# Query blocks every sixth slot, first-tile heads singly, and a gather ring that grows in three steps

## The diff under test

Query block 4 is computed before the slots, behind block 1, and the other eleven stand before slots 4, 10, 16, ... 64. All eight heads of the first tile are scored and routed one at a time (before: four singly, then two pairs), their scores at slots 5, 17, ... 65; the late work starts at slot 67 instead of 57, and the transposes of the other tokens' rows at slot 100 instead of 90. The ring has 7 places up to slot 43, 9 from slot 44 and 11 from slot 68; before, it had 7 up to slot 57 and then 11.

```diff
--- before.py
+++ after.py
@@ -155,7 +155,7 @@
 
         WSLOT = DC * 512
         NW = 2
-        NEAR_ROWS, ALL_ROWS, MORE_FROM = 7, 11, 58
+        ALL_ROWS, RING = 11, ((0, 7), (44, 9), (68, 11))
         RESIDUAL = 278
         HEAD = PTOP
         ROUNDS = sum(SLOTS)
@@ -412,22 +412,22 @@
 
         FILL = {"start": 1, "T2": 2, "turned": (1, 1), "select": (2, 2), "softmax": (2, 3), "next": (1, 0)}
         slots = [(t, s) for t in range(3) for s in range(SLOTS[t])]
-        units = [(0, h, 1) for h in range(4)] + [(t, h, 2) for t in range(3) for h in range(0, SLOTS[t] // HEAD, 2) if (t, h) > (0, 2)]
+        units = [(0, h, 1) for h in range(PH)] + [(t, h, 2) for t in range(1, 3) for h in range(0, SLOTS[t] // HEAD, 2)]
         first_slot = [sum(SLOTS[0:t]) + HEAD * h for t, h, _ in units]
         CONV_FILL = (7, 1)
         SUB_ORDER = (0, 2, 1, 3)
-        BLOCKS_FIRST = (2, 3, 0, 1)
-        BLOCK_AT = {1: 4, 4: 5, 9: 6, 13: 7, 18: 8, 23: 9, 28: 10, 33: 11, 38: 12, 43: 13, 48: 14, 53: 15}
-        SCORE_AT = {5: 2, 14: 3, 34: 4, 54: 5}
-        LATE = list(range(57, 57 + 2 * 15, 2))
-        H2_COPY, H2_REST = 60, 90
+        BLOCKS_FIRST = (2, 3, 0, 1, 4)
+        BLOCK_AT = {4 + 6 * n: 5 + n for n in range(11)}
+        SCORE_AT = {5 + 12 * n: 2 + n for n in range(6)}
+        LATE = list(range(67, 67 + 2 * 15, 2))
+        H2_COPY, H2_REST = 60, 100
         ROUTE_STEPS = 16
-        SCORED = [0, 0] + [next(j for j, n in SCORE_AT.items() if n == unit) + 2 for unit in (2, 3, 4, 5)] + [LATE[k] + 2 for k in range(4, 9)]
+        SCORED = [0, 0] + [j + 2 for j in SCORE_AT] + [LATE[k] + 2 for k in range(4, 9)]
         ROUTE_PLAN, ROUTED_AT = [], [0]
         left = ROUTE_STEPS
         for i in range(ROUNDS):
             n, unit = 0, len(ROUTED_AT)
-            while unit < len(units) and i >= SCORED[unit] and n < (2 if units[unit][2] == 1 else 1):
+            while unit < len(units) and i >= SCORED[unit] and n < (2 if unit < 4 else 1):
                 n, left = n + 1, left - 1
                 if not left:
                     ROUTED_AT.append(i)
@@ -438,7 +438,7 @@
 
         home, turn, before = [], [], []
         for i in range(ROUNDS):
-            n = NEAR_ROWS if i < MORE_FROM else ALL_ROWS
+            n = [rows for first, rows in RING if first <= i][-1]
             held = home[-n + 1:] if i else []
             free_rows = [at for at in range(n) if at not in held]
             home.append(next((at for at in free_rows if at not in home), free_rows[0]))
@@ -912,7 +912,7 @@
                     pe.matmul(b[:, :], g2sel[:, s * P:(s + 1) * P], adaG[:, half, :], start=True, stop=False)
                     A.close(pe.matmul(b[:, :], ones[0:1, :], biasG[:, half * 512:(half + 1) * 512], start=False, stop=True))
                 elif k < 8:
-                    score_unit(k + 2)
+                    score_unit(k + 4)
                 elif k == 8:
                     b = A.open(pe)
                     for r in range(4):
```

## The computation

```python
def block_fn(hb):
    q = (hb @ w_q).reshape(PEER_BLOCK, PEER_HEADS, 2, PEER_QDIM // 2).astype(jnp.float32)
    s = jnp.einsum('thpd,phkd->thpk', q, sub_keys.astype(jnp.float32))
    s1, i1 = lax.top_k(s[:, :, 0], PEER_TOPK)
    s2, i2 = lax.top_k(s[:, :, 1], PEER_TOPK)
    cand = (s1[..., :, None] + s2[..., None, :]).reshape(PEER_BLOCK, PEER_HEADS, PEER_TOPK * PEER_TOPK)
    cidx = (i1[..., :, None] * PEER_KEYS + i2[..., None, :]).reshape(PEER_BLOCK, PEER_HEADS, PEER_TOPK * PEER_TOPK)
    top_s, top_pos = lax.top_k(cand, PEER_TOPK)
    e = jnp.take_along_axis(cidx, top_pos, axis=-1)
    g = jax.nn.softmax(top_s, axis=-1)
    act = jax.nn.gelu(jnp.einsum('thkd,td->thk', u_tab[e], hb).astype(jnp.float32))
    return jnp.einsum('thk,thkd->td', (g * act).astype(hb.dtype), v_tab[e])
```

## Where the time went without the edit

| | |
|---|---|
| median of 3 runs | 1126.34 us (1126.26 to 1126.61) |
| the profiled execution's own time | 1125.66 us |
| its span in the trace | 1123.9 us |
| PE, DVE, ACT, POOL busy | 87%, 64%, 35%, 27% |
| first gather of the slots | 374.22 us |
| share of the chain that ended last | PE 45%, DMA 41%, DVE 8%, ACT 4% |
| slices 18 to 39 of 40 (from about 478 us) | 418 to 422 GB/s |

### Profiler output for the unedited kernel

How to read it: one execution, slowest core, us unless ns; L and a number is a source line. 1 busy time by engine, 2 the same in 40 slices (tenths; PEclk the granted TensorE clock), 3 DMA queues, 4 the chain that set the end, 5 groups by cost and what they waited for, 6 DMA issues and landing times.

```text
span 1123.9 us, 11349 instructions
## 1 busy us (share of the span) xinstructions
PE 974.5 (87%) x3389; PEld 498.1 (44%) x3389; DVE 722.9 (64%) x1766; ACT 394.6 (35%) x1134; POOL 301.9 (27%) x330
## 2 busy tenths in 40 slices
PE   6898889999999899999998877777887777887787
PEld 3446766676677655555453322222222222222222
DVE  2357466888654877476888888886454444544544
ACT  2111223222411355344455344344333333333332
POOL 0111001002000233334444333333333333333330
PEclk9999999999999999999999999999999999999999
DMA  9952333769556899999999999999999999999994
GB/s 316 356 210 83 116 116 122 258 218 302 132 189 215 331 360 383 408 420 419 420 419 420 419 420 420 420 422 419 420 420 420 420 420 419 420 421 419 421 420 172
DMA packets 81936, 379.91 MB, mean 338 GB/s; under 512 B 7004, under 2 KB 16472, under 8 KB 45012
## 3 DMA queue, kind: packets, MB, share of 16 engines
q0 software_dynamic: 44736, 312.90, 68.5%
q1 hardware_dynamic: 36966, 66.19, 17.2%
q10 hardware_dynamic: 174, 0.11, 0.0%
HBM read 377.59 MB, written 1.59 MB: 337 GB/s over the span
## 4 chain that ended last, share of the span: by engine, by line
PE 45%; DMA 41%; DVE 8%; ACT 4%; issue 2%; SPq 0%; POOL 0%; DVEq 0%; ACTq 0%; POOLq 0%
DMA big<-peer_uv,oT 35%; PE twoA L580 7%; PE twoD L953 7%; PE twoD L955 7%; PE twoA L893 5%; DMA r<-peer_uv,oT 4%; PE twoD L834 3%; PE twoA L558 2%; DVE big L1854 2%; PE twoA L503 2%; DMA big<-w_in 1%; PE twoD L822 1%; PE twoA L734 1%; ACT big L1303 1%; PE twoA L708 1%
## 5 line engine op out<-in xcount | busy, mean ns | idle before, releaser
L1075 POOL DMA_INDIRECT big<-peer_uv,oT x259 | 244.8, 945 | 489.8 <-PE twoD L955 370.8
L953 PE MATMUL twoD<-big 128*128 128x512 f32 x518 | 284.6, 631 | 102.4 <-ACT big L1303 99.3
L1854 DVE CUSTOM_DVE_ANT_0 big<-big,twoA 128x1024 f32<-128x1024 f32 x145 | 177.1, 1221 | 166.5 <-DMA big<-peer_uv,oT 166.1
L955 PE MATMUL twoD<-big 128*128 128x512 f32 x518 | 265.1, 593 | 0.0
L953 PEld LDWEIGHTS twoD<-big 128*128 128x128 f32 x518 | 82.5, 189 | 279.3 <-ACT big L1303 246.0
L1298 ACT ACTIVATE oT<-oT 128x1 f32<-128x1 f32 x288 | 58.1, 202 | 346.0 <-DVE oT L1854 342.6
L1854 DVE CUSTOM_DVE_ANT_0 big<-big,twoD 128x1024 f32<-128x1024 f32 x114 | 139.0, 1219 | 52.8 <-DMA big<-peer_uv,oT 50.5
L955 PEld LDWEIGHTS twoD<-big 128*128 128x128 f32 x518 | 98.6, 190 | 124.4 <-issue 124.4
L1303 ACT ACTIVATE big<-ctab,oT 128x128 f32<-128x128 f32 x288 | 115.6, 401 | 9.4
L580 PE MATMUL twoA<-hT,big 128*128 128x288 f32 x448 | 116.3, 416 | 0.0
L580 PEld LDWEIGHTS twoA<-hT,big 128*128 128x128 f32 x448 | 85.3, 194 | 28.4 <-issue 5.9
(11 more groups left out here) (351 smaller groups left out, 955.2 us busy)
## 6 DMA issues: line engine op xcount, KB each, us to landing
big<-w_ada SPq DMA_DIRECT2D x12, 2048.0 KB, 8.4
big<-w_in SPq DMA_DIRECT2D x5, 2048.0 KB, 14.1
big<-w_in SPq DMA_DIRECT2D x9, 1024.0 KB, 7.5
big<-peer_w_q SPq DMA_DIRECT2D x3, 2048.0 KB, 8.4
big<-peer_uv,oT POOLq DMA_INDIRECT x259, 22.9
big<-w_out SPq DMA_DIRECT2D x2, 2048.0 KB, 11.5
big<-w_conv_out SPq DMA_DIRECT2D x1, 2048.0 KB
big<-w_attn_out SPq DMA_DIRECT2D x2, 1024.0 KB, 17.6
```

Of the source, the lines that this page charges most:

```text
L953: pe.matmul(acc[0][:, :], diag[j % NDG], row[:, 0:512], start=(s == 0), stop=(s == SLOTS[t] - 1), skip_group_check=True)
L955: mm = pe.matmul(acc[1][:, :], diag[j % NDG], row[:, 512:D], start=(s == 0), stop=(s == SLOTS[t] - 1), skip_group_check=True)
L1075: pool.indirect_dma_start(pairs[home[i]], None, peer_uv, bass.IndirectOffsetOnAxis(ap=eidx[:, t, s:s + 1], axis=0)).then_inc(row_in[home[i ...
L1854: dve.tensor_tensor_reduce(out=row, in0=row, in1=h2tok[t][:, :], scale=1.0, scalar=0.0, op0=ALU.mult, op1=ALU.add, accum_out=dots[:, t, s: ...
```

## Expected

In the first 70 of 288 slots, gather transfers at about 420 GB/s and TensorE's blocks and slots were taken as nearly coinciding limits. 5.5 us recovered minus 2.6 gave 2.9 us gained: 1123.4 us, range 1120.2 to 1126.6.

## Timing with the edit

Run time stayed within half a per cent, up by 0.29%.

| | before | changed |
|---|---|---|
| median | 1126.3 us (1122.74 to 1131.33, 20 runs) | 1128.69 us (1123.76 to 1134.31, 20 runs) |
| ratio | | 1.0029, 95% interval 1.002 to 1.0039 |
| span of the profiled execution | 1123.9 us | 1127.1 us |
| first gather of the slots | 374.22 us | 374.00 us |
| PE, DVE, ACT, POOL busy | 87%, 64%, 35%, 27% | 86%, 65%, 36%, 27% |

The change makes the kernel 0.29% slower, 3.3 us by the ratio. Forecast was 2.9 us faster.

A forecast was written before the change was run, and what follows sets the result against it.

The forecast's parts named there:

- the price of the ring's steps: At slots 44 and 68, where the ring grows, late asks waiting for blocks 11 and 15: 1.3 us lost each, 2.6 together.
- The second of the two: The ask for slot 68, waiting for block 15 at slot 64: said to behave like slot 44's, charged 1.3 us.
- The gain at the start: First 70 slots: blocks spaced by six keep TensorE from falling behind; 5.5 us recovered of 7.9 us of transfer lost.
- Block 4 ahead of the slots: At the first slots: slot 0 about 3 us later, as ScalarE copies block 4 first, but slot 1 earlier.
- After that the transfers are saturated and nothing else moves the end: Behind 463.5 us: transfers stay saturated, so 7.9 us is the most to be won.
- The strongest contrary case in the prediction: Ring steps drain the queue 3 us each, VectorE's routing holds the start's old pace: about 1127 us; no chance of its own.

## Looking back

### Why the prediction was wrong

The prediction said 1123.4 us, 2.9 us faster, as the difference of 5.5 us recovered in the first slots and 2.6 us lost where the ring of gather buffers grows. Measured were 1128.7 against 1126.3 us, ratio 1.0029 (1.002 to 1.0039).

**The main cause of the measured outcome** is the place of the ring's two steps. The ask for slot 44 waits until query block 11, at slot 40, has been computed, 9.03 us after the ask before it, and that for slot 68 waits for block 15, at slot 64, 15.17 us after the one before. In each the queued gathers run out, and the transfer rate, on which this stage depends, falls from 420 to 25 GB/s in its lowest microsecond in the first and to 0 in the second. In slices of 4.5 us the rate falls short by 3.4 and 4.4 us of transfer. With the two steps moved 3 and 5 slots later, and nothing else, the idle time of the asking engine ahead of the two asks shrank from 8.09 and 14.23 us to 2.94 each, 7.7 us worth of bytes came back in that stretch, and the kernel took 1122.44 us where the kernel before, beside it, took 1124.92: 0.25% less instead of 0.29% more, by the ratios a difference of about 6.1 us. With steps as tight put into the kernel before, whose blocks and routes stayed as they were, it took 1133.13 us against the same 1124.92, 0.63% more.

**The step that failed: the price of the ring's steps.** The prediction saw both waits, named their causes and put the first at about 9.5 us; it was 9.03. It then called that near the 9.0 us that a gather takes to land, and charged 1.3 us without working it out. Measured were 3.4 us. Two terms were missing. The queue was empty some 8 us after the last ask, not 9. Of the seven places only a part was still in flight: 8 us at 420 GB/s are 3.4 MB, by this estimate about three gathers of 1 MB, and the other places held rows that had landed and waited for TensorE, since a place stays occupied from its ask until its slot is multiplied. And a transfer does not start at its ask: with the ask at 491.35 us the rate was 25 GB/s in 492 to 493 us and 369 in 494 to 495. With 9.03 - 8 + 2.15 us (from the ask to the middle of 493 to 494, the stretch in which the rate comes back) one gets 3.2 us, near the 3.4 of the slices. The 2.15 us are read from the same hole, so this sum explains it and does not test it; the second hole does. The Trainium skill, page "DMA: Bandwidth & Descriptors", section "Anatomy of one DMA — SWDGE (gpsimd) path", gives a fixed cost of about 2.0 us per transfer beside its bytes, most of it behind the last byte; this trace has the pause of about 2 us ahead of the returning data.

**The second of the two was charged like the first.** The prediction said that the same held for block 15 and the ask for slot 68, and so carried 1.3 us over to a wait that was never worked out. It is 15.17 us between asks, since with nine places the ask for slot 67 goes out after slot 58, and slots 59 to 63 and the block before slot 64 lie between, with 2.2 us in which TensorE stood still ahead of slots 62 and 63. What was queued with nine places lasted 13 us, until about 553.6 us. 15.17 - 13.0 + 2.15 gives 4.3 us, and the slices show 4.4: the same two terms, with the 2.15 us taken from the first hole, price this one too. The two together were 7.8 us instead of 2.6, and this alone turns the sign: 5.5 - 7.8 would be 2.3 us slower.

**The gain at the start: right in kind, partly mis-sized.** That blocks every fifth slot, or every fourth, hold TensorE at or behind the pace of the transfers, and blocks every sixth do not, fits the traces: in the first 90 us of gathers the changed kernel moved 35.12 MB against 33.56, 1.56 MB or 3.7 us more. The prediction had 5.5. All of the gain lies behind 414 us. From 378 to 414 us the changed kernel lost 4.1 us of transfer and the kernel before 4.0, and that loss, which the prediction took for partly recoverable, stayed; what would remove it was not tried. By the bytes, 3.7 - 7.8 is 4.1 us slower; the ratio gives 3.3 (2.3 to 4.4), and from the first gather's ask to the last one's the two traces differ by 3.5 us (720.5 against 717.0).

**Block 4 ahead of the slots brought nothing.** The prediction had slot 0 about 3 us later (3.8 measured) but slot 1 earlier. Slot 1 did start earlier, at 392.74 us instead of 393.36, but this was all, and block 5 started at 398.39 us where before it started at 398.51. ScalarE, in order, copied block 4 before it weighed slot 0; TensorE stood still for 2.86 us, then ran slots 0 and 1 with a granted clock of 0.66 in 390 to 395 us, between its two levels of 1.2 and 2.4 GHz. The Trainium skill, page "TensorE: Matmul & The Clock Gate", section "Part 1: The HAM clock gate (the "warmup" mystery)", has the lower level follow an idle stretch; the trace agrees, with the idle 2.86 us ahead of the fall. In another kernel, with block 4 back at slot 1, 2.75 us of idle time brought no fall. With block 4 back at slot 1, and the ring's steps later, the kernel took 1121.6 us, against 1122.44 with block 4 ahead: the intervals of their ratios overlap. A loss of some 2 us by block 4 ahead is possible (the bytes of the first 90 us differ by 2.3 us, with different clocks), but neither shown nor refuted.

**"After that the transfers are saturated and nothing else moves the end" was wrong.** The prediction said this of the time behind 463.5 us. It is true of the kernel before, and was carried over to the changed one; both holes lie in the stretch that it set aside. The strongest contrary case in the prediction, the two steps draining the queue for 3 us each with no gain at the start, gave about 1127 us; the steps were in it, at less than the 3.4 and 4.4 us that they cost, and its own terms do not give its time: 6 us lost and nothing gained would be about 1132 us. Two readings of the prediction were off without effect on its sum: the place that opens with block 11 is the ring's eighth, not its ninth, and a slot on TensorE is two printed rows 0.86 us apart, not four; a block and five slots make 12.48 us, where it has 12.46.

**What is shown and what is not.** That the tight steps cause the loss is shown from both sides: moving them away turned it into a gain, and putting them into the kernel before made that slower. Singly routed heads were tried only together with the wide spacing: both together are faster than the kernel before once the steps are right, and what each does alone is not shown. Of the two ring layouts that starved nothing, 9 places from slot 47 and 11 from slot 73 took 1122.44 us, and one step from 7 to 11 at slot 68, whose first two asks go to places long free, took 1122.38: the middle step in itself brings nothing that was measured.

### What to carry to other kernels

When a buffer ring grows into memory that other work still reads, put the step where the ordinary wait for the oldest place ends later than the work that frees the new one (here: the ring of 7 at the block's slot plus 7, the ring of 9 at the block's slot plus 9), or let places that are already free come first; an in-order asking engine makes one early new place hold back all behind it. Price a gap between asks not by its length alone but against what is queued when it begins, and add the time that the transfers take to come back: a wait of 8.09 us cost 3.4 us, and one of 7.81 us with two more megabytes queued cost nothing. And after a change has removed one limit, go through the whole stretch in which it moves waits, also where the kernel before was saturated: the gain of 3.7 us was real and stood under a loss of 7.8.

### What the runs showed of the hardware

After the queue of gathers had run empty, about 2 us passed between an ask and the return of the transfer rate: with the ask at 491.35 us, 25 GB/s in 492 to 493, 188 in 493 to 494, 369 in 494 to 495; with that at 555.85 us, 0 GB/s until 557, 123 in 557 to 558, 246 in 558 to 559. TensorE's granted clock in the first slots differs between executions of the same order of work: 0.73 in 385 to 390 us in the kernel before, 0.71 there in that kernel with the tight ring steps, and 1.00 from 385 to 395 us in the kernel with block 4 back at slot 1, after the same idle time of 2.75 us ahead of slot 0.
